# Two weight blocks ahead of the compression weights, four page slots ahead of the second split, and no first barrier

**Profile.** The page is one execution under the profiler, slowest core; times in us unless marked ns, Lnnn a source line. Parts: engine busy times, 40 slices in busy tenths (PEclk is TensorE's granted clock), DMA queues, the critical chain, the costliest instruction groups (busy, mean ns, idle before and its releaser), DMA issues.

```text
span 1831.8 us, 35999 instructions
## 1 busy us (share of the span) xinstructions
PE 1724.0 (94%) x13797; PEld 1676.3 (92%) x13797; DVE 754.8 (41%) x1161; ACT 582.2 (32%) x830; POOL 197.9 (11%) x381
## 2 busy tenths in 40 slices
PE   5999989999999998999999978888899999979996
PEld 5999989999999998988999878888899999979996
DVE  3233223332222214454443556663453444445585
ACT  4333233332222213333333322343232333323431
POOL 0000000000000010000000057247300000010000
PEclk9999999999999978999999998999999999989998
DMA  9455555554444253222223545455623444586673
GB/s 270 137 152 149 162 155 150 149 149 144 137 137 124 65 166 95 67 80 64 66 78 104 162 109 151 121 142 136 165 75 94 127 137 139 148 265 167 175 221 110
DMA packets 352166, 249.39 MB, mean 136 GB/s; under 512 B 17101, under 2 KB 333971, under 8 KB 351026
## 3 DMA queue, kind: packets, MB, share of 16 engines
q1 hardware_dynamic: 335234, 207.38, 40.5%
q0 software_dynamic: 16848, 40.91, 7.2%
HBM read 230.03 MB, written 27.03 MB: 140 GB/s over the span
## 4 chain that ended last, share of the span: by engine, by line
PE 49%; DVE 4%; DMA 2%; SPq 2%; issue 2%; ACT 2%; DVEq 1%; POOLq 0%; POOL 0%; PEldq 0%; ACTq 0%; PEld 0%
PE bank L657 7%; PE bank L658 7%; PE bank L659 7%; PE bank L673 3%; PE bank L674 3%; PE bank L675 3%; PE bank L1062 3%; PE bank L1063 3%; PE bank L1064 3%; PE bank L851 2%; SPq L434 1%; DVE wl L645 1%; DMA wst<-in_w_out 1%; ACT wh L640 1%; PE bank L938 1%
## 5 line engine op out<-in xcount | busy, mean ns | idle before, releaser
L657 PE MATMUL bank<-xh,wh 128*128 128x260 f32 x1952 | 566.5, 290 | 0.3 <-issue 0.3
L658 PE MATMUL bank<-xl,wh 128*128 128x260 f32 x1952 | 556.0, 285 | 0.0
L659 PE MATMUL bank<-xh,wl 128*128 128x260 f32 x1952 | 555.5, 285 | 0.0
L645 DVE TENSOR_TENSOR wl<-wst,wh 128x2048 fp32r<-128x2048 f32 (+1 forms) x141 | 288.9, 2049 | 361.1 <-ACT wh L640 361.0
L657 PEld LDWEIGHTS bank<-xh,wh 128*128 128x128 f32 x1952 | 373.5, 191 | 0.9 <-issue 0.7
L658 PEld LDWEIGHTS bank<-xl,wh 128*128 128x128 f32 x1952 | 373.1, 191 | 0.0
L659 PEld LDWEIGHTS bank<-xh,wl 128*128 128x128 f32 x1952 | 372.6, 191 | 0.0
L640 ACT ACTIVATE wh<-wst 128x2048 fp32r<-128x2048 f32 (+1 forms) x141 | 243.0, 1723 | 138.7 <-PE bank L659 104.3
L1062 PE MATMUL bank<-xh,wh 128*128 128x264 f32 (+1 forms) x512 | 148.2, 289 | 11.7 <-DVE wl L645 11.7
L673 PE MATMUL bank<-xh,wh 128*128 128x260 f32 x512 | 155.7, 304 | 0.0
L674 PE MATMUL bank<-xl,wh 128*128 128x260 f32 x512 | 145.6, 284 | 0.0
(11 more groups left out here) (320 smaller groups left out, 2412.1 us busy)
## 6 DMA issues: line engine op xcount, KB each, us to landing
wst<-in_w_in SPq DMA_DIRECT2D x77, 1024.0 KB, 5.7
wst<-in_w_out SPq DMA_DIRECT2D x32, 1024.0 KB, 6.0
stage<-in_cache_cmp_k SPq DMA_DIRECT2D x128, 128.0 KB, 2.1
stage<-in_cache_cmp_v SPq DMA_DIRECT2D x128, 128.0 KB, 2.1
merge_gates<-sig POOLq DMA_DIRECT2D x32, 260.0 KB, 2.4
sig<-merge_gates POOLq DMA_DIRECT2D x32, 260.0 KB, 2.9
wst<-in_w_up_pool SPq DMA_DIRECT2D x16, 512.0 KB, 4.3
wst<-in_w_up_nsa SPq DMA_DIRECT2D x16, 512.0 KB, 4.2
```

What stands on the lines that cost most here:

```text
L645: dve.tensor_tensor(wl[:, b, 0:k], wst[:, b, 0:k], wh[:, b, 0:k].bitcast(F32), ALU.subtract).then_inc(w_lo[b], 1)
L657: pe.matmul(bank[:, 0:HALF], wh[:, b, k, :], hi[:, rows], start=(at == 0), stop=False)
L658: pe.matmul(bank[:, 0:HALF], wh[:, b, k, :], lo[:, rows], start=False, stop=False)
L659: last = pe.matmul(bank[:, 0:HALF], wl[:, b, k, :], hi[:, rows], start=False, stop=end)
```

**Starting point.**

- median of 3 runs: 1837.46 us (1833.54 to 1839.86)
- the profiled execution's own time: 1833.37 us
- its span: 1831.8 us
- mean granted TensorE clock: 0.969
- PE busy: 1724.0 us (94%)
- DVE busy: 754.8 us (41%)
- ACT busy: 582.2 us (32%)
- HBM read and written: 230.03 MB and 27.03 MB

**Computes.**

```python
def project(x, w_in, b_in):
    h = x @ w_in + b_in
    u, z_pool, q, kv, g_nsa, z_nsa, g_mrg = jnp.split(h, SPLIT_IDX, axis=-1)
    ...

def compress(k, pe, w1, w2):
    B, L = k.shape[:2]
    n = L // CMP_BLOCK                      # CMP_BLOCK = 32, HEAD_DIM = 128
    blk = k[:, :n * CMP_BLOCK].reshape(B, n, CMP_BLOCK, N_KV_HEADS, HEAD_DIM) + pe[:, None, :]
    h = jax.nn.silu(jnp.einsum('bnjhd,jde->bnhe', blk, w1))
    return h @ w2

def gather_past(cache, page_table):
    db, n_pages = page_table.shape
    return cache[page_table].reshape(db, n_pages * PAGE_SIZE, N_KV_HEADS, HEAD_DIM)
...
    k_cmp = jnp.concatenate([gather_past(c_cmp_k, page_table), kv[:, :, 0]], axis=1)
    v_cmp = jnp.concatenate([gather_past(c_cmp_v, page_table), kv[:, :, 1]], axis=1)
    kc = compress(k_cmp, pe_k, w1_k, w2_k)
    vc = compress(v_cmp, pe_v, w1_v, w2_v)
```

**Patch.** SyncE issues the second gate block's load after page slot 1, ahead of slots 2 and 3 and of the K compression weights. For V, block 9 is issued right after block 8, ahead of the first V sequence's pages and of the V compression weights. In the very first sequence of the K half, ScalarE and VectorE copy out all four page slots before they split the second block; in all other sequences the split stays between slots 1 and 2. The first barrier's wait is gone on all four engines, which still count up its semaphore; TensorE waits instead until the last piece of `xl` has been written. VectorE's loop is rewritten with its first round unrolled.

```diff
--- before.py
+++ after.py
@@ -351,8 +351,9 @@
             sp.wait_ge(small_in, 128)
             for slot in range(4):
                 load_pages(cache_cmp_k, slot * 4, slot, stage, page_in)
+                if slot == 1:
+                    load_unit(1, 0, gate_unit(1), first=True)
             sp.dma_start(w1[:, :, :], cmp_w1_k[0].rearrange("j d e -> d j e")).then_inc(w1_in, 16)
-            load_unit(1, 0, gate_unit(1), first=True)
 
             def shift_window(b):
 
@@ -369,10 +370,10 @@
             for kv, cache in enumerate((cache_cmp_k, cache_cmp_v)):
                 if kv == 1:
                     load_unit(0, 4, gate_unit(8))
+                    load_unit(1, 4, gate_unit(9))
                     load_sequence(cache, 0, 29)
                     sp.wait_ge(acc_ready, NB)
                     sp.dma_start(w1[:, :, :], cmp_w1_v[0].rearrange("j d e -> d j e")).then_inc(w1_in, 16)
-                    load_unit(1, 4, gate_unit(9))
                 load_sequence(cache, 1, kv * 32 + 1)
                 with sp.Fori(1, NB // 2) as r:
                     for par in range(2):
@@ -510,7 +511,7 @@
             select(gsel[:, :], ALU.is_ge, 0, [[-G, 16]], 1, 0.0)
             select(gsel[:, :], ALU.is_ge, G - 1, [[G, 16]], -1, 0.0)
             pool.drain().then_inc(const_ready, 1)
-            barrier(pool, 1)
+            pool.sem_inc(phase, 1)
 
             def spill_gates(before, fills):
 
@@ -705,8 +706,10 @@
             for k in range(KD):
                 last = pe.transpose(pb[5][:, k * NB:(k + 1) * NB], xs1[:, k * P:(k + 1) * P], ident[0:NB, 0:NB])
             last.then_inc(x_tr, 1)
-            barrier(pe, 1)
-
+            pe.sem_inc(phase, 1)
+
+
+            pe.wait_ge(x_lo, KD + 1)
 
             def turn_pages(fill, slot):
 
@@ -1113,7 +1116,7 @@
             act.activation(xh[:, :, SEQ:ROWS], pb[5][:, 0:KD * NB].rearrange("p (k b) -> p k b", b=NB), copy
                            ).then_inc(x_hi, 1)
             split_hi(act, 0, 0, first=True)
-            barrier(act, 1)
+            act.sem_inc(phase, 1)
 
             def out_tile(dst, b, n, t, func=ident_f, done=None):
 
@@ -1151,9 +1154,13 @@
                 out_pages(0)
                 out_pages(1)
 
-                split_hi(act, 1 - par, fill + par, first=True)
+                first = kv + par == 0 and isinstance(r, int) and r == 0
+                if not first:
+                    split_hi(act, 1 - par, fill + par, first=True)
                 out_pages(2)
                 out_pages(3)
+                if first:
+                    split_hi(act, 1, 0, first=True)
                 act.wait_ge(acc_ready, n + 1)
                 if new_w1:
                     bias_of_pe(kv)
@@ -1434,7 +1441,7 @@
             dve.tensor_tensor(xl[:, :, SEQ:ROWS], pb[5][:, 0:KD * NB].rearrange("p (k b) -> p k b", b=NB),
                               xh[:, :, SEQ:ROWS].bitcast(F32), ALU.subtract).then_inc(x_lo, 1)
             split_lo(dve, 0, 0)
-            barrier(dve, 1)
+            dve.sem_inc(phase, 1)
 
             def at(tensor, i):
                 return tensor[:, bass.ds(i, 1), :].rearrange("p o r -> p (o r)")
@@ -1449,22 +1456,30 @@
 
 
             dve.sem_inc(t_evac[0], 1)
+            def compress_sequence(kv, r, par, first=False):
+                n = r * 2 + (kv * NB + par)
+
+                def out_pages(slot):
+                    dve.wait_ge(t_ready[0], n * 4 + (slot + 1))
+                    spread(dve, par, slot, 0).then_inc(t_evac[0], 1)
+
+                out_pages(0)
+                out_pages(1)
+                if not first:
+                    split_lo(dve, 1 - par, r + (kv * 4 + par))
+                out_pages(2)
+                out_pages(3)
+                if first:
+                    split_lo(dve, 1, 0)
+                dve.wait_ge(z_ready, n + 1)
+                dve.tensor_tensor(s1, s1z, s1g, ALU.mult).then_inc(s1_ready, 1)
+
             for kv in range(2):
-                with dve.Fori(0, NB // 2) as r:
+                compress_sequence(kv, 0, 0, first=kv == 0)
+                compress_sequence(kv, 0, 1)
+                with dve.Fori(1, NB // 2) as r:
                     for par in range(2):
-                        n = r * 2 + (kv * NB + par)
-
-                        def out_pages(slot):
-                            dve.wait_ge(t_ready[0], n * 4 + (slot + 1))
-                            spread(dve, par, slot, 0).then_inc(t_evac[0], 1)
-
-                        out_pages(0)
-                        out_pages(1)
-                        split_lo(dve, 1 - par, r + (kv * 4 + par))
-                        out_pages(2)
-                        out_pages(3)
-                        dve.wait_ge(z_ready, n + 1)
-                        dve.tensor_tensor(s1, s1z, s1g, ALU.mult).then_inc(s1_ready, 1)
+                        compress_sequence(kv, r, par)
             split_lo(dve, 1, 8)
 
             with dve.Fori(0, 9) as i:
```

**Effect.** Run time went down by 1.1%.

The changed kernel took 1816.11 us (median of 4 runs, 1815.31 to 1817.36) against 1835.5 us for the kernel before, with the runs beside it counted in (4 runs, 1832.97 to 1839.86). The ratio is 0.9892, with a 95% interval of 0.987 to 0.9915: 1.1% less time, clear of the noise. The profiled execution took 1816.42 us, its span was 1814.9 us and its mean granted TensorE clock 0.972.

The account below looks back on a forecast made before the run. It took the kernel to be bound by TensorE where the change acts. Waits and half clock (6.4 + 7.4 + 2 + 1.9 = 17.7 us) and 0.9 us at the start came off 1837.5 us: 1819 us, range 1813 to 1828.

Parts of the forecast that it names:

- Both long waits go whole: First sequence of each half: TensorE's waits for VectorE's page copy vanish, 6.4 us in K and 7.4 us in V.
- Half clock behind each wait, about 2 us each: Stretches after the K and V waits, at 0.50 and 0.52 clock, return to full clock, counted as 2 and 1.9 us.
- No new wait for the compression weights: Moved compression weights must not become a new wait; V weights land in time, K has half a microsecond at risk.
- The opposite outcome: Compression weights land so late in both halves that products inherit waits and half clock: 1838 or 1840 us; same 0.06, slower 0.02.
- The start, counted at 0.9 us: Slot 0 transposes may run during VectorE's split: up to 1.7 us, nothing if its signal follows the split; 0.9 counted.
- The sum: Whole kernel: 17.7 us from waits and half clock plus 0.9 us at the start, taken from 1837.5 us, giving 1818.9 us.

**Why the prediction was right, and where one term of it was not.**

**The main cause.** In the first sequence of each half of the compression stage, TensorE stood still for 6.4 us (K) and 7.4 us (V) until VectorE had copied a page slot. VectorE could not copy, because it waited in program order for the split of a weight block that lay behind 2 MB of compression weights in the load queue; in the V half its load was moreover not issued before the last K product had ended (218.34 against about 180 us now). The change removed both waits and the half clock behind them: the traces are 19.3 us apart at about 617 us in the changed kernel, of which 9.9 us come from the start and the K half and 9.4 us from the V half, and the medians are 19.4 us apart. Putting the V block back behind the V weights cost 9.1 us of the median (1825.25 against 1816.11 us) and brought back a wait of 7.2 us. Undoing both K measures cost 10.2 us (1826.27 us) and brought back a wait of 8.6 us. Together the two are, within the noise, the whole of the result. (The kernel before had medians of 1834.23 to 1836.32 us in the three sets of measurements, so a difference between sets is good to about 2 us; the waits in the traces are the firmer evidence.)

**Both long waits go whole: right.** The forecast counted 6.4 + 7.4 us for them, and no wait for a page copy is left in the stage. It blamed the place of the block behind the 2 MB; in the V half the later issue has its part too, and no run tells the two shares apart.

**Half clock behind each wait, about 2 us each: right.** The granted clock showed 0.50 to 0.52 for some 4.3 us after each wait, which is the lower of the two levels (1.2 against 2.4 GHz); the same work takes 2.4 us at full clock in the changed kernel, so 1.9 us each were paid. In the K half the product behind it was another 0.3 us longer (7.73 against 7.40 us), 2.3 us in all. When the V wait was brought back, the 4.3 us at 0.51 came back with it. The Trainium skill, TensorE: Matmul & The Clock Gate, section "HAM oscillation — how this bites in real kernels", describes work that restarts at half rate after a wait and so pays twice for it. By that rule a removed wait is worth more than its own length, and the traces agree: a wait of 7.2 us, brought back alone, cost 9.3 us.

**No new wait for the compression weights: right.** The forecast put half a microsecond at risk in the K half, as TensorE would want them at about 39.6 us. The product started at 40.34 us without an idle row, 0.8 us after the weights had landed, and in the V half at 222.58 us, 4.0 us after. The opposite outcome that the forecast named, weights so late that the product inherits both waits, did not come.

**The start, counted at 0.9 us: a middle between two bounds, near the truth by luck.** The forecast took the gain as 1.7 us or nothing, by whether VectorE's signal on its queue comes before or after its split has ended, and booked the middle. The trace settles the question for the upper bound: TensorE started the transposes at 23.40 us, when VectorE's split ran from 23.12 to 25.41 us, so the signal does not wait for the end of the instruction ahead of it. The first matmul of the block then waited for the split alone and came 27.20 - 25.47 = 1.7 us earlier, as the upper bound said. The Trainium skill, PSUM — Partial Sum Buffer, section "Engine vs sequencer instructions", says that a bare increment waits only until earlier instructions are dispatched, and the trace agrees; it also warns that such an increment is no sign of completion. In this kernel it guards only the free state of a bank, which the split does not touch. What the forecast had left out is that this lead is not kept: the transposes and the matmuls behind them ran at half clock (0.54 over 7 us), the clock rose at about 30 us in both kernels, and at slot 1 of the pages 31.5 - 30.4 = 1.1 us was left. At the end of the program nothing of it could be measured: with the first barrier put back alone the kernel took 1816.02 us against 1816.11 us, though 1 us is within the scatter of the runs. By the traces the changed kernel was still 1.6 us ahead of that one at 617 us; then one stretch of the same work ran at a clock of 0.91 in the changed kernel and at 1.00 in this one, which is 2.1 us and covers it. With both K measures undone the lead at the start was worth nothing, as TensorE then only waited the longer for the late block (8.6 us instead of 6.4).

**What the forecast did not see: the K half was cured twice.** It named the block's place in the queue and the later split together. With the block late and the split late the kernel took 1815.83 us, with the block early and the split early 1815.05 us, and only with both undone did the 10 us come back. A late block harms nothing if no page copy stands behind its split, and an early split harms nothing if its block is there. One of the two would have done.

**The sum.** The terms gave 18.6 us. The traces showed 19.3 us at about 617 us and 16.9 us at the end of the program, and the medians 19.4 us. Of the 2.4 us between the two traces' figures, 1.4 us were lost in the stretch from 617 us on (24.8 against 23.4 us), where the clock falls at a different moment from trace to trace; the rest was not traced. The median over the runs is the better measure of the whole.

**What to carry to other kernels.**

When TensorE waits for a copy, follow the copying engine's own program order upwards: here the copy was ready to run and stood behind a split whose data sat behind a large transfer that nobody needed yet. Look also at what the loading engine itself waits for before it issues the load. Either load the small early thing first, or let the engine do what others wait for before what it must itself wait for; in the K half here one of the two was enough, so test each alone before keeping both. Price a removed long wait of TensorE with the half clock that the trace shows behind it (here 1.9 to 2.3 us behind waits of 6.4 and 7.4 us; the wait of 1.4 us behind the first product left the clock at 1.00). A head start into a stretch at half clock was worth less than its length here: 1.1 us of 2.2 us at the next page slot.

**What was not expected of the hardware.**

- A block of 1 MB landed 13.2 us after its issue in the kernel before, where it followed the 2 MB of compression weights at once, and 6.3 us after its issue in the changed kernel, where it followed page loads. SyncE also spent 5.73 us on issuing it in the first case and 0.43 us in the second. In the kernel with only the K block late again it was 12.7 us and 5.21 us.
- The changed kernel and the one in which only the first split was early again reached the same work at the same time (617.21 and 617.22 us), and in the first the granted clock fell to its lower level some 3 us earlier than in the second. The piece took 24.8 us in the first and 22.7 us in the second. A difference of 2 us between two single traces of this kernel is therefore no evidence of a cause.
